# A mixture-of-experts layer: float32 blocks of weights multiplied as loaded, in place of rounded halves

**Profiler page.** One profiled execution on the slowest core, in us unless ns is written; L12 is line 12 of the kernel. 1 busy time (PEld: TensorE's weight loads), 2 busy tenths in 40 slices (PEclk: granted clock), 3 DMA queues, 4 the chain that ended last, 5 costly groups with the idle time before them and its releaser, 6 DMA issues.

```text
span 1389.4 us, 21666 instructions
## 1 busy us (share of the span) xinstructions
PE 1243.3 (89%) x8292; PEld 1083.9 (78%) x8292; DVE 1107.3 (80%) x1469; ACT 636.9 (46%) x687; POOL 261.8 (19%) x229
## 2 busy tenths in 40 slices
PE   5899679899899920799999999999999999999993
PEld 1465445555588810799999999999999999999993
DVE  3468899897556898488888888888888888888886
ACT  4324335433533220455555555555555555555562
POOL 2215241200011102002201211210220221121144
PEclk9999899999999955799999999999999999999997
DMA  9832210223033262479988988988998898898885
GB/s 327 267 94 64 91 61 31 91 91 117 31 110 105 107 212 70 155 264 277 281 269 277 291 252 285 298 256 274 279 279 271 278 283 256 291 288 248 287 277 184
DMA packets 251382, 287.23 MB, mean 207 GB/s; under 512 B 5904, under 2 KB 239520, under 8 KB 251344
## 3 DMA queue, kind: packets, MB, share of 16 engines
q1 hardware_dynamic: 239224, 251.72, 55.5%
q0 software_dynamic: 10592, 30.19, 8.4%
q10 hardware_dynamic: 1528, 4.81, 0.9%
HBM read 263.10 MB, written 23.60 MB: 206 GB/s over the span
## 4 chain that ended last, share of the span: by engine, by line
PE 57%; DVE 1%; DMA 0%; POOL 0%; ACT 0%; issue 0%; POOLq 0%; ACTq 0%; DVEq 0%
PE ps L1469 40%; PE ps L1471 15%; PE ps L1427 1%; PE ps L1440 1%; PE ps L1429 1%; DMA x_c<-h_rows,gi_ctx 0%; DVE split L1123 0%; POOL out_dram L779 0%; PE ps L1446 0%; DVE o_c L1186 0%; DVE o_l L1194 0%; DVE xt L1166 0%; DVE x_l L1251 0%; ACT junk L628 0%; DVE raw L1224 0%
## 5 line engine op out<-in xcount | busy, mean ns | idle before, releaser
L1469 PE MATMUL ps<-xt,split 128*128 128x288 f32 x2048 | 510.9, 344 | 2.8 <-DVE xt L1166 2.8
L1471 PE MATMUL ps<-xt,split 128*128 128x144 f32 x2048 | 472.5, 231 | 0.0
L1123 DVE TENSOR_TENSOR split<-raw,split 128x2048 fp32r<-128x2048 f32 x192 | 438.1, 2283 | 0.0
L566 ACT ACTIVATE split<-raw 128x2048 fp32r<-128x2048 f32 x192 | 367.1, 1913 | 148.3 <-PE ps L1471 148.3
L1471 PEld LDWEIGHTS ps<-xt,split 128*128 128x128 f32 x2048 | 395.5, 193 | 0.0
L1469 PEld LDWEIGHTS ps<-xt,split 128*128 128x128 f32 x2048 | 388.4, 190 | 2.8 <-issue 2.8
L1469 PE MATMUL ps<-hid,split 128*128 128x288 f32 x1024 | 255.0, 344 | 1.2 <-DVE hid L1128 1.2
L1471 PE MATMUL ps<-hid,split 128*128 128x144 f32 x1024 | 235.7, 230 | 0.0
L1321 PE MATMUL ps<-h_t,raw 128*128 128x384 f32 x576 | 195.4, 501 | 24.3 <-ACT r_a L491 22.1
L1471 PEld LDWEIGHTS ps<-hid,split 128*128 128x128 f32 x1024 | 196.9, 192 | 0.0
L1469 PEld LDWEIGHTS ps<-hid,split 128*128 128x128 f32 x1024 | 193.3, 189 | 1.9 <-issue 0.9
(11 more groups left out here) (262 smaller groups left out, 1351.9 us busy)
## 6 DMA issues: line engine op xcount, KB each, us to landing
raw<-in_w_exp_gate_dram SPq DMA_DIRECT2D x64, 1024.0 KB, 5.1
raw<-in_w_exp_up_dram SPq DMA_DIRECT2D x64, 1024.0 KB, 5.1
raw<-in_w_exp_down_dram SPq DMA_DIRECT2D x64, 1024.0 KB, 5.7
raw<-in_w_mod_dram SPq DMA_DIRECT2D x24, 1024.0 KB, 11.8
raw<-in_w_in_dram SPq DMA_DIRECT2D x6, 1024.0 KB, 7.3
y_rows<-x POOLq DMA_DIRECT2D x9, 512.0 KB, 5.1
h_rows<-hn POOLq DMA_DIRECT2D x9, 512.0 KB, 2.9
raw<-y_rows SPq DMA_DIRECT2D x9, 512.0 KB, 5.6
```

Source lines behind the costliest of these rows:

```text
L566: act.activation(split[:, j % SPLIT, 0, :, :], raw[:, slot(MOE0 + j), :, :], ACT.Copy).then_inc(hi_done, 1)
L1123: dve.tensor_tensor(split[:, j % SPLIT, 1, :, :], raw[:, slot(MOE0 + j), :, :], split[:, j % SPLIT, 0, :, :].bitcast(f32), ALU.subtract).t ...
L1469: pe.matmul(out[:, 0:2 * CAP], split[:, j % SPLIT, 0, c, i * P:(i + 1) * P], src[:, c, :, :].rearrange("p h n -> p (h n)"), start=(c == 0) ...
L1471: ins = pe.matmul(out[:, 0:CAP], split[:, j % SPLIT, 1, c, i * P:(i + 1) * P], src[:, c, 0, :], start=False, stop=(c == KC - 1))
```

**Starting point.**

| what | value |
|---|---|
| time, median of 3 (range) | 1395.61 us (1395.61 to 1396.57) |
| span of the profiled execution | 1389.4 us |
| TensorE products, busy | 1243.3 us (89%) |
| TensorE weight loads, busy | 1083.9 us (78%) |
| VectorE, busy | 1107.3 us (80%) |
| ScalarE, busy | 636.9 us (46%) |
| data moved | 287.23 MB, 207 GB/s over the span |

**Reference program.**

```python
def _ec_moe(h, w_router, w_exp_gate, w_exp_up, w_exp_down):
    flat = h.reshape(N, D)
    aff = softmax(einsum('nd,de->ne', flat, w_router))
    g, idx = lax.top_k(aff.T, cap)
    xs = flat[idx]
    hid = silu(einsum('ecd,edf->ecf', xs, w_exp_gate)) * einsum('ecd,edf->ecf', xs, w_exp_up)
    out = einsum('ecf,efd->ecd', hid, w_exp_down) * g[..., None]
    y = zeros((N, D)).at[idx.reshape(-1)].add(out.reshape(-1, D))
```

**Patch.** The blocks of a unit go to TensorE as loaded, in plain float32, against plain float32 inputs: one product of 144 columns a block. The halves, their rings and their additions go. The ring has twelve units, a unit's place is free once its products are done, and each unit has its own semaphore. ScalarE takes SiLU straight from PSUM, VectorE multiplies straight out of PSUM, ScalarE copies the down products; both 128-row halves of a unit's output share a PSUM bank, and four banks are used in turn. The final norm's loads reuse the first five places of the ring; on VectorE all final norms but the last gathered rows come ahead of the last scaling.

```diff
-        split = sb("split", [P, SPLIT, 2, KC, UW], f32r, stack=moe)
+        more = sb("more", [P, UPE - RAW, KC, UW], stack=moe)
-        xt = sb("xt", [P, KC, 2, CAP], f32r, stack=moe)
+        xt = sb("xt", [P, KC, CAP], stack=moe)
-        hid = sb("hid", [P, KC, 2, CAP], f32r, stack=moe)
+        hid = sb("hid", [P, KC, CAP], stack=moe)
...
             with sp.Fori(1, NE) as e:
                 for j in range(UPE):
-                    sp.wait_ge(lo_done, e * UPE + (j - RAW + 1))
+                    sp.wait_ge(unit_done, e * UPE + (j + 1 - UPE))
                     load_expert(e, j)
...
-            def split_high(e, j):
-                act.activation(split[:, j % SPLIT, 0, :, :], raw[:, slot(MOE0 + j), :, :], ACT.Copy).then_inc(hi_done, 1)
+            def silu(e, k):
+                act.wait_ge(unit_done, e * UPE + (2 * k + 1))
+                act.activation(gate_s[:, k % 2, :, :], ps[:, 2 * k % BANKS, 0:2 * CAP].rearrange("p (i n) -> p i n", i=2),
+                               ACT.Silu).then_inc(gate_read, 1)
+            def keep_down(e, k):
+                act.wait_ge(unit_done, e * UPE + (9 + k))
+                act.activation(down[:, 2 * k:2 * k + 2, :], out[:, :, 0:CAP_L], ACT.Copy)
+                act.activation(down_c[:, 2 * k:2 * k + 2, :], out[:, :, CAP_L:CAP], ACT.Copy).then_inc(down_read, 1)
...
-            def split_low(e, j):
-                dve.tensor_tensor(split[:, j % SPLIT, 1, :, :], raw[:, slot(MOE0 + j), :, :],
-                                  split[:, j % SPLIT, 0, :, :].bitcast(f32), ALU.subtract).then_inc(lo_done, 1)
+            def hidden(e, k):
+                dve.wait_ge(unit_done, e * UPE + (2 * k + 2))
+                dve.wait_ge(gate_read, e * 4 + (k + 1))
+                dve.tensor_tensor(hid[:, 2 * k:2 * k + 2, :],
+                                  ps[:, (2 * k + 1) % BANKS, 0:2 * CAP].rearrange("p (i n) -> p i n", i=2),
+                                  gate_s[:, k % 2, :, :], ALU.mult).then_inc(up_read, 1)
...
-            for j in range(UPE - LAG, UPE):
-                after_product(NE - 1, j)
-                for t in range(2 * j - 15, min(2 * j - 13, NT - 1)):
-                    last_norm(t)
+            for t in range(NT):
+                last_norm(t)
             scatter_index(NE - 1)
             scale_rows(NE - 1)
-            last_norm(NT - 1)
...
                 for i in range(2):
-                    out = ps[:, 2 * (j % 3) + i, :]
                     for c in range(KC):
-                        pe.matmul(out[:, 0:2 * CAP], split[:, j % SPLIT, 0, c, i * P:(i + 1) * P],
-                                  src[:, c, :, :].rearrange("p h n -> p (h n)"), start=(c == 0), stop=False)
-                        ins = pe.matmul(out[:, 0:CAP], split[:, j % SPLIT, 1, c, i * P:(i + 1) * P], src[:, c, 0, :],
-                                        start=False, stop=(c == KC - 1))
+                        ins = pe.matmul(ps[:, j % BANKS, i * CAP:(i + 1) * CAP], e_unit(j)[:, c, i * P:(i + 1) * P],
+                                        src[:, c, :], start=(c == 0), stop=(c == KC - 1))
```

More of the change, by code:

```diff
@@ L29 @@
 TILES_A = 4
-SPLIT = 4
 UPE = 12
+BANKS = 4
 ROWS = {}
@@ L113, in hybrid_step_kernel @@
             y_hi = sb("y_hi", [P, RAW - D // UW, KC, UW], f32r, stack=over)
-        assert slot(OUT0) == 0 and slot(MOE0) == D // UW
+        assert slot(OUT0) == 0
         raw = sb("raw", [P, RAW, KC, UW])
@@ L202, in hybrid_step_kernel @@
         phase1.close()
-        split = sb("split", [P, SPLIT, 2, KC, UW], f32r, stack=moe)
+        more = sb("more", [P, UPE - RAW, KC, UW], stack=moe)
+        sb("unused", [P, 2 * KC * UW], stack=moe)
         sb("g2_kept", [P, 2 * D], stack=moe)
@@ L208, in hybrid_step_kernel @@
         x_c = sb("x_c", [CAP_C, D], stack=moe)
-        xt = sb("xt", [P, KC, 2, CAP], f32r, stack=moe)
-        gate_f = sb("gate_f", [P, 2, 2, CAP], stack=moe)
+        xt = sb("xt", [P, KC, CAP], stack=moe)
         gate_s = sb("gate_s", [P, 2, 2, CAP], stack=moe)
-        up_f = sb("up_f", [P, 2, CAP], stack=moe)
-        hid_f = sb("hid_f", [P, 2, 2, CAP], stack=moe)
-        hid = sb("hid", [P, KC, 2, CAP], f32r, stack=moe)
+        hid = sb("hid", [P, KC, CAP], stack=moe)
         down, down_c = sb("down", [P, KC, CAP_L], stack=moe), sb("down_c", [P, KC, CAP_C], stack=moe)
@@ L250, in hybrid_step_kernel @@
         top_ready, top_turned, routed = sem("top_ready"), sem("top_turned"), sem("routed")
[L251 to L256, removed]
+        e_loaded = [sem(f"expert_unit_loaded_{j}") for j in range(UPE)]
+        gi_ready, gathered, x_turned, xt_front, xt_back = (sem("gather_index_ready"), sem("gathered"), sem("x_turned"),
+                                                           sem("xt_front"), sem("xt_back"))
+        unit_done, gate_read, up_read, down_read = sem("unit_done"), sem("gate_read"), sem("up_read"), sem("down_read")
         rows_turned, out_scaled, scattered = sem("rows_turned"), sem("out_scaled"), sem("scattered")
@@ L268, in hybrid_step_kernel @@
         SMALL = 16 * 12
-        END_STEP = 8
+        END_STEP = 4
         def tile(s):
             return slice(TILES[s] * P, (TILES[s] + 1) * P)
-        LAG = 3
         def vec(name):
@@ L291, in y_end, with e_unit @@
             a = t % 2 * (KC // 2)
-            return raw[:, slot(MOE0 + (UPE - RAW) + t // 2), a:a + KC // 2, :].rearrange("p k n -> p (k n)")
+            return raw[:, t // 2, a:a + KC // 2, :].rearrange("p k n -> p (k n)")
+        def e_unit(j):
+            return raw[:, j, :, :] if j < RAW else more[:, j - RAW, :, :]
         def out_tile(t):
@@ L352, in load_expert @@
                 src = w[0, bass.ds(e, 1), :, k * UW:(k + 1) * UW] if first else w[0, e:e + 1, :, k * UW:(k + 1) * UW]
-                sp.dma_start(raw[:, slot(MOE0 + j), :, :], src.rearrange("o (k p) n -> p (o k) n", p=P))\
-                  .then_inc(loaded[slot(MOE0 + j)], 16)
+                sp.dma_start(e_unit(j), src.rearrange("o (k p) n -> p (o k) n", p=P)).then_inc(e_loaded[j], 16)
             for s in range(NT):
                 load_residual(s)
+            sp.wait_ge(mix_done, NT)
             for j in range(UPE):
[L359 to L362, removed]
+                if j == 10:
+                    sp.wait_ge(hn2_ready, NT)
                 load_expert(0, j)
@@ L374, in _ @@
                     if t % 2 == 0:
-                        sp.wait_ge(lo_done, (NE - 1) * UPE + (UPE - RAW) + t // 2 + 1)
+                        sp.wait_ge(unit_done, (NE - 1) * UPE + t // 2 + 1)
                     sp.dma_start(y_end(t), y_rows[t * P:(t + 1) * P, :]).then_inc(y_loaded[t], 16)
@@ L568, in hidden_high @@
[L568 to L585, removed]
@@ L587, in input_high @@
-            def input_high(e):
-                act.wait_ge(x_turned, e + 1)
[L589 to L594, removed]
@@ L596, in expert @@
-            def expert(e, is_first, is_last):
-                for j in range(UPE):
[L598 to L603, removed]
+            def silu(e, k):
+                act.wait_ge(unit_done, e * UPE + (2 * k + 1))
+                if not (isinstance(e, int) and e == 0 and k < 2):
+                    act.wait_ge(up_read, e * 4 + (k - 1))
+                act.activation(gate_s[:, k % 2, :, :], ps[:, 2 * k % BANKS, 0:2 * CAP].rearrange("p (i n) -> p i n", i=2),
+                               ACT.Silu).then_inc(gate_read, 1)
@@ new lines, in keep_down, with input_front @@
+            def keep_down(e, k):
+                act.wait_ge(unit_done, e * UPE + (9 + k))
+                out = ps[:, k, 0:2 * CAP].rearrange("p (i n) -> p i n", i=2)
+                act.activation(down[:, 2 * k:2 * k + 2, :], out[:, :, 0:CAP_L], ACT.Copy)
+                act.activation(down_c[:, 2 * k:2 * k + 2, :], out[:, :, CAP_L:CAP], ACT.Copy).then_inc(down_read, 1)
+            def input_front(e):
+                act.wait_ge(x_turned, e + 1)
+                act.activation(xt[:, :, CAP_L:CAP], ps[:, 5, 0:KC * CAP_C].rearrange("p (k n) -> p k n", k=KC), ACT.Copy)
+                act.activation(xt[:, 0:4, 0:CAP_L], ps[:, 6, :].rearrange("p (k n) -> p k n", k=4), ACT.Copy)\
+                   .then_inc(xt_front, 1)
@@ L604, in expert @@
+            def expert(e, is_last):
+                for j in range(UPE):
+                    if j < 8 and j % 2 == 0:
+                        silu(e, j // 2)
+                    if j == 8 and not is_last:
+                        input_front(e + 1)
+                    if j >= 8:
+                        keep_down(e, j - 8)
                     if is_last and j >= END_STEP:
@@ L611, in last_norm @@
                 act.activation(junk2[:, :], y_end(t), ACT.Square, accum_out=sumsq[:, 2, t:t + 1]).then_inc(sq3_ready, 1)
[L613 to L618, removed]
+            input_front(0)
+            expert(0, False)
             with act.Fori(1, NE - 1) as e:
-                expert(e, False, False)
-            expert(NE - 1, False, True)
+                expert(e, False)
```

(101 more changed lines are left out.)

**Forecast.** The prediction took TensorE to bound the experts' stage. Its products were to add 18 us, and start and end together to take off 1.5 us, giving 1412 us, between 1394 and 1438, with chance 0.72 of slower by over 0.2%.

**Outcome.** The kernel now needs 0.87% less time.

The changed kernel takes 1381.76 us (median of 4, 1377.91 to 1382.91) against 1395.61 us; the ratio is 0.9913 with a 95% interval of 0.9894 to 0.9932. It is faster by some 14 us, where 16 us slower was forecast. The profiled execution took 1381.8 us, its span is 1379.8 us.

The account below looks back on a forecast made before the run.

Parts of the forecast that it names:

- its start and end: Start and end of the experts: the inputs' rounding goes, copying is traded for a last norm; together 1.5 us less.
- This step: Experts' stage: TensorE sets the time, idle 2.8 us before first products of 2048 blocks, so freeing VectorE, ScalarE, SyncE gains nothing.
- the rounding of the inputs alone: Start of the experts: rounding the first expert's inputs, some 2 us between its turning and its first product, goes.
- The lower bound: Experts' products: 327 ns at 384 columns, scaled by proportion to 144, gives 123 ns an instruction, 245 ns a block: no gain.
- This term of 18 us: Experts' stage: between both bounds, 125 to 126 ns an instruction, 251 ns a block; 3072 x 6 = 18 us more.
- The upper bound of 131 ns: Experts' products: if changes of weights set the pace (L1402, 16 columns), a block takes 261 ns, the stage grows 49 us.
- a last norm that now stands ahead of the scaling: End of the kernel: about 1 us of copying is traded for this norm.

**Why the prediction was wrong.**

The main cause of the gain lies at the start of the experts, not in their products. From the routing's first turning to the first product the kernel took 23.1 us before and 12.3 us after, 10.8 us less; the experts' stage gave 5.3 us more, and the end took 2.1 us back, together the 14 us measured. Moving the first three subtractions of the old kernel's splitting behind a few small copies, and nothing else, took 1390.08 us against 1395.99 us; with the first expert's later loads held until the gather had landed as well, it took 1386.21 us against 1395.55 us (ratio 0.9943, interval 0.9925 to 0.9960). So about 8.4 of the 14 us could be had in the old kernel without the change.

The forecast's error has another centre than the gain. It lies some 30 us above the time: 23 of them are the experts' stage (18 us more forecast, 5.3 us less measured), and 7 are its start and end (1.5 us less forecast, 8.7 us less measured).

*"Taking the splitting ... from VectorE ... therefore frees engines that are not waited for."* This step failed. It held in the steady stage, where TensorE was busy without a gap. At the start TensorE did wait: the row of the first turning of the gathered inputs carried an idle 13.8 us ahead of it, with the gather named as what ended it. VectorE had delayed that gather: GpSimd's small instruction ahead of it lasted 6.48 us beside three subtractions and 0.18 us without. The Trainium skill (SBUF — State Buffer, Who interferes with whom) says that a VectorE instruction with two SBUF inputs contends with a GpSimd instruction that reads SBUF, over a port pair that is an exclusive lock; the trace agrees, 6.48 us against 0.18 us. And each subtraction freed a place in the ring, so the loads of the next units ran beside the gather (6.60 us from its second issue to the turning of its rows, 3.55 us after the change without them; with those loads held and nothing else changed, the old kernel took 3.62 us there). The forecast had priced this start at 2 us, for the rounding of the inputs alone; that term was right (1.86 us), and the two larger ones were not looked for.

*"I estimate between the two, 125 to 126 ns an instruction or 251 ns a block: 3072 x 6 = 18 us more."* The lower bound was right, the place above it was not. A plain float32 instruction of 144 columns takes 122.5 ns, the lower bound (scaling by columns from the instruction of 384). This term of 18 us is the mis-sized one. The upper bound of 131 ns was a mean with slow clock in it: of the nine groups of sixteen instructions of 16 columns, eight took 1.90 us, some 112 ns an instruction from start to start, and the ninth 3.60 us at a granted clock of 0.50. With 72 columns a plain float32 instruction of the changed kernel runs at 112 ns too. So what an instruction costs beside its columns, most likely its change of weights, is below 122.5 ns and hides under 144 columns. The Trainium skill (TensorE: Matmul & The Clock Gate, Wait — 56ns, not 53.3ns?) gives the spacing of products as columns over 2.4 GHz plus 2.5 ns; if each of the two instructions streams its columns twice, which is an estimate from the 327 ns of the one with 384, that is 288 / 2.4 + 2.5 = 122.5 ns, and the trace agrees; for 384 columns it is 322.5 ns against the 327 measured. The old pair's 245 ns were another thing that came out alike: with 72 of its 432 columns removed, all from the second product, it still took 245 ns. So the second product's columns did not set its price; what set the share of the first was not shown.

The stage, forecast 18 us longer, is 5.3 us shorter: 2.8 us over the fourteen middle experts (49.89 us an expert before, 49.68 us after), 0.6 us in the first and 1.8 us in the last, where the old kernel's products had waited 1.2 us for hidden values. These parts are read from the traces, not tried.

*"... at the end about 1 us of copying is traded for a last norm that now stands ahead of the scaling."* The mechanism is right, the size was off: about 0.5 us was allowed for it, and 2.1 us are lost. By the trace two squares of tiles wait behind the last copies on ScalarE and the last norms on VectorE wait for them, so the last scaling begins 6.2 us after the last unit, where it was 3.0 us.

**What to carry to other kernels.**

An engine off the critical path in steady state can still set the start: cut the span at events that both kernels have, and price the first pass by its own waits, the long one on a gather first of all. Whoever takes VectorE work away should look for GpSimd instructions and gathers beside it. When one matrix product replaces two, ask whether columns or changes of weights set the pace of each; two costs that come out equal need not have one cause. Before a mean is taken as a bound, its groups at the full clock should be read by themselves.

**What the runs showed of the hardware.**

- A GpSimd instruction on 128 x 1 values stood still through three VectorE subtractions in a row (6.48 us against 0.18 us), but came in after the first where each waited for the one before (2.08 us); that this wait made the difference was not tried by itself.
- The issue of an indirect DMA on GpSimd stretched beside such subtractions: 0.88 us alone, 2.23 us in the old kernel with its subtractions later; 1.07 and 3.04 us for the larger one. The Trainium skill (SBUF — State Buffer, Who interferes with whom) reports a probe in which such instructions did not stall a DMA and infers that they leave descriptor generation alone; here the issue took longer, and which part of it waited is not shown.
- A plain float32 instruction with its own change of 128 x 128 weights took 112 ns with 72 columns and with 16, and 122.5 ns with 144. A pair of float32r products took 245 ns whether the second had 144 columns or 72.
- In the two kernels with fewer columns the granted clock stayed at 0.50 (1.2 GHz) up to some 630 or 650 us, with TensorE busy 20 of 20 us, and then rose to 1.00; in the changed kernel it rose some 4 us after the first product.
